# Two expert layers and a long convolution on one core: the combination moved into the experts' block, another order of work in the convolution

## The edit

It has four parts. The combination's programs are appended to the experts' block, behind one semaphore that ScalarE raises when all rows are stored; the gathered rows lie where the ring was. After layer 0, VectorE no longer scales the whole rows: it makes a diagonal 128x128 matrix of inverse roots, TensorE multiplies `h` by it, and the gain is applied where the products leave PSUM. Products with the identity, whose results nobody reads, are put into TensorE's program in the routing and in the combination. In the convolution the signal's spectrum of order 0 starts ahead of the filters' spectrum, the layer norm is split up, and the conformer's output product goes between the inverses of order 1.

```diff
+        def make_diagonal(dve, t):
+            r = rows_of(t)
+            dve.wait_ge(s_root, t + 1)
+            dve_chain.link(dve, dve.reciprocal(inv_root[0:r, t:t + 1], root[0:r, t:t + 1]))
+            dve.tensor_scalar(xn[0:r, t, D - P:D - P + r], ident[0:r, 0:r], inv_root[0:r, t:t + 1], None, ALU.mult).then_inc(s_xn, 1)
+        def turn_scaled(pe, t):
...
+                    last = pe.matmul(ps[:, bank + half, c * P:c * P + r], hc[:, 4 * half + c, :], xn[0:r, t, D - P:D - P + r],
+                                     start=True, stop=True)
+        def scale_half(dve, yT, t, half):
...
+            dve.tensor_tensor(yT[:, 4 * half:4 * half + 4, time_cols(t)], turned(2 * t % 8 + half, t),
+                              gcol[:, 4 * half:4 * half + 4].unsqueeze(2).to_broadcast([P, 4, r]), ALU.mult).then_inc((s_low, s_high)[half], 1)
+        def scale_low(act, yT, t):
...
+            for c in range(4):
+                last = act.mul(yT[:, c, time_cols(t)], src[:, c, :], gcol[:, c:c + 1])
+        def keep_busy(pe, count, bank):
+            for _ in range(count):
+                pe.matmul(ps[:, bank, :], ident[:, :], ident[:, :].unsqueeze(1).to_broadcast([P, 4, P]), start=True, stop=True)
...
             def route_tensor(pe):
+                keep_busy(pe, 5, SPARE_BANK)
                 pe.wait_ge(s_M, 1)
...
                 last.then_inc(s_nt, 1)
+                keep_busy(pe, 1, SPARE_BANK)
                 pe.wait_ge(s_mine, 1)
...
                         bases(pe)
+                        keep_busy(pe, 3, SPARE_BANK)
                         turn_pair(pe, 0)
...
+                        act.sem_inc(s_all, 1)
+                        combine_scalar(act)
...
+            def gpsimd(pool):
+                pool.wait_ge(s_all, 1)
+                for n in range(2 * tiles):
...
+            def vector(dve):
+                for t in range(tiles + 2):
+                    if t < tiles:
+                        add_rows(dve, t)
+                    if 1 <= t <= tiles:
+                        make_diagonal(dve, t - 1)
+                    if t >= 2:
+                        scale_half(dve, yT, t - 2, 1)
...
+            def tensor(pe):
...
+                        keep_busy(pe, 2 if t else 8, 2 * t % 8)
+                        turn_scaled(pe, t)
...
                         turn_z(pe, 0)
+                        filters(pe, 0, 1)
+                        filters(pe, 0, 2)
+                        pe.wait_ge(s_tables, 16 * 6)
+                        pe.wait_ge(s_mu, 1)
+                        z_spectrum(pe, 0, (0, 1))
+                        pe.wait_ge(s_zero, 1)
+                        filter_spectrum(pe, 0)
+                        z_spectrum(pe, 0, (2, 3))
+                        pe.wait_ge(s_cx, 2)
                         pe.wait_ge(s_sq, 1)
                         channel_sums(pe, sq, s_s2)
-                        filters(pe, 0, 1)
-                        pe.wait_ge(s_wc, 16 * HYC)
                         pe.wait_ge(s_ms, 1)
-                        pe.wait_ge(s_out, HYC)
-                        for j in range(2):
-                            conformer_out(pe, j)
-                        filters(pe, 0, 2)
-                        for j in range(2, JOBS):
-                            conformer_out(pe, j)
...
-                        filter_spectrum(pe, 0)
-                        z_spectrum(pe, 0)
+                        z_spectrum(pe, 0, (4,))
                         for c in range(HYC):
                             if c < FT:
                                 filters(pe, 1, c)
                             inverse(pe, 0, c)
                         filter_spectrum(pe, 1)
                         turn_z(pe, 1)
-                        z_spectrum(pe, 1)
+                        for group in ((0, 1), (2, 3), (4,)):
+                            z_spectrum(pe, 1, group)
+                        pe.wait_ge(s_wc, 16 * HYC)
+                        pe.wait_ge(s_out, HYC)
+                        pe.wait_ge(s_cx, FC + 2)
                         for c in range(HYC):
+                            if c < HYC - 1:
+                                conformer_out(pe, 2 * c)
+                                conformer_out(pe, 2 * c + 1)
                             inverse(pe, 1, c)
+                        conformer_out(pe, JOBS - 2)
+                        conformer_out(pe, JOBS - 1)
```

More of the change, by code:

```diff
@@ L211, in load_column_gain, with load_column_factors @@
             sp.dma_start(gcol[:, :], gain[0:1, :].rearrange("o (q c) -> (o q) c", c=KC)).then_inc(s_router, 16)
+        def load_column_factors(sp, gain):
+            sp.dma_start(gcol[:, :], gain[0:1, :].rearrange("o (q c) -> (o q) c", c=KC)).then_inc(s_gain, 16)
+        def make_diagonal(dve, t):
[4 more added lines that the diff above has]
+        def turn_scaled(pe, t):
+            r, bank = rows_of(t), 2 * t % 8
+            pe.wait_ge(s_xn, t + 1)
+            hc = h[0:r, t, :].rearrange("p (q c) -> p c q", c=KC)
+            for half in range(2):
+                for c in range(4):
+                    last = pe.matmul(ps[:, bank + half, c * P:c * P + r], hc[:, 4 * half + c, :], xn[0:r, t, D - P:D - P + r],
+                                     start=True, stop=True)
+                last.then_inc(s_turned, 1)
+        def scale_half(dve, yT, t, half):
+            r = rows_of(t)
+            if t == 0:
+                dve.wait_ge(s_gain, 16)
+            dve.wait_ge(s_turned, 2 * t + 1 + half)
+            dve.tensor_tensor(yT[:, 4 * half:4 * half + 4, time_cols(t)], turned(2 * t % 8 + half, t),
+                              gcol[:, 4 * half:4 * half + 4].unsqueeze(2).to_broadcast([P, 4, r]), ALU.mult).then_inc((s_low, s_high)[half], 1)
+        def scale_low(act, yT, t):
+            src = turned(2 * t % 8, t)
+            if t == 0:
+                act.wait_ge(s_gain, 16)
+            act.wait_ge(s_turned, 2 * t + 1)
+            for c in range(4):
+                last = act.mul(yT[:, c, time_cols(t)], src[:, c, :], gcol[:, c:c + 1])
+            last.then_inc(s_low, 1)
         def scale_router(dve, L, wr):
@@ L439, in moe_sems, with moe_phase @@
             return [sem_again("moe_" + n) for n in names]
-        def moe_phase(L, ring, scope, tiles, bank):
+        def moe_phase(L, ring, scope, tiles, bank, combination):
             ring.place(scope, RING - EARLY)
@@ L451, in moe_phase, with combination_parts @@
                                    xgT[:, :, :, :].rearrange("p a c n -> p (a c n)"), fresh, xg, s_x)
-                return expert_phase(L, moe_sems, al, ring, tiles, xgT, xg, s_x, tail)
+                def combination_parts(s_all):
+                    inner.close()
+                    scope.close()
+                    return combination(s_all)
+                return expert_phase(L, moe_sems, al, ring, tiles, xgT, xg, s_x, tail, combination_parts)
         def gather(pool, p, xg, s_x):
@@ L680, in route_phase, with expert_phase @@
                                                                    s_mine, s_list, s_idx, s_fresh, s_tiles)
-        def expert_phase(L, sems, al, ring, tiles, xgT, xg, s_x, tail):
+        def expert_phase(L, sems, al, ring, tiles, xgT, xg, s_x, tail, combination_parts):
             tag = f"m{L}_"
@@ L957, in _ @@
                                 copy_y(dve, NE + j, 0)
[L958 to L1028, removed]
-            clear_norm()
@@ new lines, in _, with combination, sync, add_rows @@
+                        combine_vector(dve)
+            clear(*moe_sems("rows_added"))
+            clear_norm()
+            return (s_all, *s_w13, *s_w2, *s_xe, *s_ye, s_tx, s_txc, s_ab, s_sg, s_hd, s_th, s_thc, s_y, s_yd, s_ew, s_ex, s_eo, s_rows, s_turning, *tail_sems)
+        def combination(L, tiles, gain, xn, yg, gbc, s_all, yT=None, also=(), store=None):
+            s_add, = moe_sems("rows_added")
+            s_g = moe_sems(*(f"gather{n}" for n in range(2 * tiles)))
+            def sync(sp):
+                if yT is None:
+                    sp.wait_ge(s_all, 1)
+                    load_gain(sp, gbc, gain)
+                else:
+                    load_column_factors(sp, gain)
+                if also:
+                    sp.wait_ge(s_g[2 * tiles - 3], 16 * (L + 1))
+                for dst, src, done in also:
+                    sp.dma_start(dst, src).then_inc(done, 16)
+                if store is not None:
+                    s_out = sem("output_stored")
+                    for t in range(tiles):
+                        sp.wait_ge(s_xn, t + 1)
+                        sp.dma_start(store[0, P * t:P * t + P, :], xn[:, t, :]).then_inc(s_out, 16)
+                    sp.wait_ge(s_out, 16 * tiles)
+            def gpsimd(pool):
+                pool.wait_ge(s_all, 1)
+                for n in range(2 * tiles):
+                    t, k = divmod(n, 2)
+                    r = rows_of(t)
+                    pool.indirect_dma_start(yg[0:r, n, :], None, ys[:, :],
```

(134 more changed lines are left out.)

86 lines of the change are left out of this document (37 added, 49 removed).

## What the kernel has to compute

```python
for layer in range(DEPTH):
    y = rmsnorm(h, norm_mix[layer])
    y = latent_neighbourhood_mixer(...) if layer % 2 == 0 else hyena_conformer_mixer(...)
    h = h + y
    h = h + hierarchical_moe(rmsnorm(h, norm_ffn[layer]), ...)     # top 2 of 32 experts for each row
h = rmsnorm(h, norm_final)

# hyena_conformer_mixer
k_freq = rfft(hyena_filters(...))                                  # filters of two orders
for o in range(2):
    z = gates[o] * fft_long_conv(z, k_freq[:, o], hy_bias[o])      # spectrum, product, inverse
c = depthwise_conv(a * sigmoid(g), dw_w, dw_b)                     # conformer branch
c = silu(layernorm(c, ln_g, ln_b))
return concatenate([z, c]) @ w_out
```

## Where the time went without the edit

| | |
|---|---|
| time, median of 3 | 1427.81 us (1424.15 to 1429.16) |
| profiled execution, its own time | 1426.67 us |
| its span | 1424.5 us |
| granted TensorE clock over the span | 0.923 |
| PE busy | 1189.3 us (83%) |
| DVE busy | 561.7 us (39%) |
| DMA of weights and all else | 299.48 MB, mean 210 GB/s |

### One profiled run, no edit

How to read it: one execution, slowest core, us unless ns; L and a number is a source line. 1 busy time by engine, 2 the same in 40 slices (tenths; PEclk the granted TensorE clock), 3 DMA queues, 4 the chain that set the end, 5 groups by cost and what they waited for, 6 DMA issues and landing times. The chain is left out here.

```text
span 1424.5 us, 16251 instructions
## 1 busy us (share of the span) xinstructions
PE 1189.3 (83%) x6394; PEld 764.5 (54%) x6394; DVE 561.7 (39%) x1062; ACT 270.6 (19%) x510; POOL 215.5 (15%) x264
## 2 busy tenths in 40 slices
PE   6999899779879997782899987979889699988870
PEld 5784566445555654441688863335355565545430
DVE  2301376642232221114468977059063422211114
ACT  3000454521111111002221223101202111100101
POOL 1110011200042221113000002022010322211102
PEclk9999899989969999996799998999999699999995
DMA  8300029627179999985322310000019699999955
GB/s 263 114 15 1 10 68 314 232 97 308 47 272 416 417 419 417 418 339 204 109 74 75 115 64 0 0 0 1 1 59 388 254 410 417 417 418 417 409 209 200
DMA packets 73593, 299.48 MB, mean 210 GB/s; under 512 B 30013, under 2 KB 30525, under 8 KB 47208
## 3 DMA queue, kind: packets, MB, share of 16 engines
q1 hardware_dynamic: 58728, 272.36, 49.3%
q0 software_dynamic: 14464, 25.49, 5.0%
q10 hardware_dynamic: 320, 0.52, 0.2%
HBM read 291.27 MB, written 48.96 MB: 239 GB/s over the span
## 5 line engine op out<-in xcount | busy, mean ns | idle before, releaser
L724 PE MATMUL ps<-m_w,m_xgT 128*64 128x256 f32 x1056 | 254.3, 396 | 42.6 <-DMA m_w<-in_moe_w 38.8
L725 PE MATMUL ps<-m_w,m_xgT 128*64 128x256 f32 x1056 | 255.0, 398 | 0.0
L724 PEld LDWEIGHTS ps<-m_w,m_xgT 128*64 128x64 f32 x1056 | 148.5, 143 | 141.0 <-issue 83.2
L725 PEld LDWEIGHTS ps<-m_w,m_xgT 128*64 128x64 f32 x1056 | 148.9, 144 | 0.0
L1817 PE MATMUL ps<-yT_c,c_w 128*128 128x264 f32 x640 | 148.0, 396 | 0.6 <-PEq L970 0.6
L742 PE MATMUL ps<-m_w,m_hT 128*64 128x512 f32 x264 | 126.3, 601 | 16.9 <-issue 15.5
L1817 PEld LDWEIGHTS ps<-yT_c,c_w 128*128 128x128 f32 x640 | 124.8, 196 | 23.8 <-issue 1.8
L743 PE MATMUL ps<-m_w,m_hT 128*64 128x512 f32 x264 | 127.4, 605 | 0.0
L806 POOL DMA_INDIRECT ys_rows<-rows,m_y_rows x64 | 63.6, 993 | 353.8 <-DVE rows L772 353.8
L768 DVE COPY m_hT<-ps 128x128 f32<-128x128 f32 x66 | 19.2, 291 | 240.5 <-PE ps L734 240.5
L755 ACT ACTIVATE m_sg<-ps 64x256 f32<-64x256 f32 x66 | 24.8, 375 | 385.0 <-PE ps L725 385.0
(11 more groups left out here) (343 smaller groups left out, 1675.2 us busy)
## 6 DMA issues: line engine op xcount, KB each, us to landing
m_w<-in_moe_w SPq DMA_DIRECT2D x198, 1024.0 KB, 25.8
ys_rows<-in_zeros SPq DMA_DIRECT2D x24, 512.0 KB, 23.7
c_w<-in_wc SPq DMA_DIRECT2D x20, 512.0 KB, 3.5
a_w<-in_wa SPq DMA_DIRECT2D x13, 512.0 KB, 5.2
xs_rows<-in_zeros SPq DMA_DIRECT2D x8, 512.0 KB, 8.3
qkT<-in_a_w_out SPq DMA_DIRECT2D x8, 512.0 KB, 24.6
xt_rows<-rows SPq DMA_DIRECT2D x8, 512.0 KB, 4.4
h<-in_x SPq DMA_DIRECT2D x4, 512.0 KB, 6.2
```

The costliest lines, as they stand in the source:

```text
L724: pe.matmul(ps[C, bank, 0:HID], x[:, c, :], w1[r][:, c, :], start=c == 0, stop=c == KC - 1)
L725: last = pe.matmul(ps[UP, bank, 0:HID], x[:, c, :], w3[r][:, c, :], start=c == 0, stop=c == KC - 1)
```

## Measured

New time over old: 0.9931, so faster.

| | before | changed |
|---|---|---|
| time, median of 7 | 1429.16 us (1423.16 to 1434.19) | 1419.01 us (1416.41 to 1420.35) |
| ratio | | 0.9931, 95% interval 0.9911 to 0.9950 |
| profiled execution, its own time | 1426.67 us | 1417.03 us |
| its span | 1424.5 us | 1414.8 us |
| granted TensorE clock over the span | 0.923 | 0.954 |

The kernel became faster by 0.7% (by the ratio some 9.9 us). The forecast was 1405 us, 23 us less than before, with 1417 us as its upper bound.

A forecast was written before the change was run, and what follows sets the result against it. The prediction took the kernel, where the change acts, to be bound by chains of waits between engines, not one engine's work. Savings of 4 + 5 + 10 + 5 = 24 us, a little held back, gave 1405 us, range 1392 to 1417 us.

The forecast's parts named there:

- VectorE sets the pace of the combination: Combination after layer 0: replacing VectorE's 1.28 us tile scaling by a 128x128 product, estimated at 0.2 us, saves 5 us over five tiles.
- cost nothing while TensorE waits anyway: Identity products: they fill TensorE's idle time for free, five of them covering only some 2 us of a 7 us gap.
- The term of 5 us: Identity products keeping TensorE's clock up: 5 us saved over both routings and the convolution's start, of up to 7 us a layer.
- the danger that the forecast named as its other side: Identity products delay the routing's chain, some 3 us a layer; order 0's spectra stall over 10 us; near 1435 us; slower 0.03.
- Joining the blocks: After each layer's last store: without the experts' block's end about 2 us is saved, 4 us in all.
- The convolution: Convolution's new order: TensorE's waits of 9.7 and 4 us go, new ones of 2.6 and some 1.4 us come; net 10 us.

## Afterwards

### Why the prediction had the direction but less than half of the gain

**The outcome.** The 9.9 us are what is left of three gains when a loss in layer 0's combination is taken off. Joining the combinations to the experts' block brought 4.3 us (that part alone on the kernel before: 1422.97 us beside 1428.11). The identity products in the routings brought 5 to 7 us (without them 1424.87 us, ratio 0.9980 instead of 0.9931). The convolution's new order brought 10 to 13 us (with the old order 1429.62 us, ratio 1.0020). Turning the rows by diagonals, together with the identity products beside it, cost 4 us by the ratios and 7.6 us in that stretch of the traces: with the rows scaled and transposed as before, everything else as changed, the kernel took 1413.05 us (0.9902), and the combination 34.0 us instead of 41.5. Each term that is a difference of ratios is uncertain by some 3 to 5 us either way. The three gains are larger than that; the loss isn't, and rests on the traces. By the ratios the terms add to some 20 us, twice the whole. By the stages of single executions they add to 12.6 us, and the stretch ahead of the first routing was 3.3 us longer, which leaves 9.3 us.

**The step that failed: "VectorE sets the pace of the combination", so the diagonal saves 5 us.** It did set the pace before (4.6 us a tile), and the diagonal does take it only 0.29 us where the scaling took 1.28. But the forecast priced the new product only on the engine that it relieves, and put its cost on TensorE, and that of the identity products ahead of it, at nothing. On TensorE eight transposes are 8 records of 1.97 us in all, at half the clock (0.50 granted). Eight float32 products are 16 records, and take 3.84 us at the full clock. With 1.88 us of identity products ahead of them TensorE needed 5.4 us a tile, and became the pace. The combination grew from 37.2 to 41.5 us although its first gather came 4.8 us sooner. That is 9 us lost on that stretch, where 5 were to be won. By the traces that is as much as the whole miss of 13 us. By the ratios it is some 9 us of it, 4 lost and 5 not won, and the rest isn't placed.

**Why a product takes so long.** The weights are every eighth column of `h`, and such a load takes 335 ns, at a granted clock of 0.63 as at 1.00. When the same product took neighbouring columns (which permutes its result, so that only this stretch counts), the load took 192 ns and a tile 2.05 us, TensorE waited for VectorE again, and VectorE's pace was 3.6 us a tile. Counted from the first gather to the projection, the combination took 38.9 us in the changed kernel, 31.9 us without its identity products, and 27.4 us without them and with neighbouring columns; with the old transposes in the joined block it took 31.2 us, and 29.9 us in another kernel that had them. So the identity products were the larger part of the loss, 7 us, and the stride of the weights the other, 4.5 us. With neither, the diagonal saved 2.4 to 3.7 us against the transposes, half or more of the 5 us forecast; with the stride alone it saved nothing. In the kernel's time, leaving the identity products of the combination out gave 1415.43 us (0.9914 instead of 0.9931), a gain no larger than the uncertainty.

The Trainium skill, "Advanced Engine Details and Errata", section SBUF Cachelines, has lines of 16 bytes in SBUF and a penalty where each access meets another line; the stride here is 32 bytes, and by that rule the traces agree for the products. They don't for the transposes of the same strided rows, whose loads have a median of 190 ns in the output phases. The Trainium skill, "TensorE: Matmul & The Clock Gate", section LDWEIGHTS, lets the load's time follow the number of columns alone; 335 and 192 ns for 128 columns each speak against it for a strided float32 operand, and the measurement decides. Why strided products pay and strided transposes don't stays open.

**That the identity products "cost nothing while TensorE waits anyway"** nearly held in the routings and failed in the combination. One identity product is two records, so five took 4.5 to 6.9 us and not some 2. In the 7 us wait ahead of the routing that was a help: they filled most of it, and the routing's first product took 0.54 us instead of 0.90. In layer 0 the clock then stayed mostly up (0.89 granted over the routing). In layer 1 it fell again in mid-routing (0.56 granted over the routing), and the three products ahead of the first transposes brought it back. In both layers the first expert ran at 0.38 us a record nearly from its start, where without them it began at 0.63. In layer 0 its first part took 3.6 us instead of 6.5, and the way to the last store was 3.5 us shorter, so the gain wasn't lost later. The term of 5 us was sized well, though for a wrong reason.

The routing itself became no shorter (14.8 and 16.7 us beside 15.4 and 16.3). Part of why is the danger that the forecast named as its other side: in layer 1 the three identity products took 5.49 us and ended after the gathered rows had come, which held the transposes up by 0.4 to 0.9 us against two kernels without such products. In the profile of the kernel with the old transposes, whose routing is the same program, it was 2 us in layer 0 (a routing of 16.8 us instead of 14.8). In the combination they stood ahead of each turn in TensorE's program, and there TensorE no longer waited.

**Joining the blocks** was forecast at 2 us a layer. It gave 4.4 us in layer 0 and 1.2 us at the end in the trace of that part alone, and 4.3 us by the ratio; the sum was about right, its split wasn't. The landing of the last store, put at about 4 us, took as little as 2.7 us.

**The convolution** was forecast at 10 us: waits of 9.7 and 4 us were to go, and new ones of 2.6 and 1.4 us to come. The trace followed that layout: both waits vanished, and the new ones of 2.5 and 1.4 us came. The block itself gave 7.3 to 8.0 us, as the clock dipped after the new waits (8.83 us for a group that takes 7.1). In two of three profiles with the old order the next phase began at the low clock and was 1.7 us longer; in that of the kernel before it wasn't (45.14 us, beside 45.13 in the changed one). By the ratios the new order gave 12.7 us; what lies above the stages isn't placed.

**What stays open.** The stretch ahead of the routing, whose program the change doesn't touch, is 3.3 us longer in the changed kernel's profile, and 2.5 to 6.5 us in those of the six experiments. In the changed kernel a part of it is the routing's logits at the low clock (3.50 us for 16 records instead of 1.95); with the old transposes these take 1.95 us, and the stretch is 3.8 us longer all the same. Whether the profiled execution of before was a lucky one or the stretch is really longer wasn't tried. Nor was the combination run with neighbouring columns and its identity products together, so their 7 us is what they cost beside strided weights.

### What to carry to other kernels

Work moved from one engine to another has to be priced on both: write down the pace of each engine for one tile, before and after, and the largest is the new pace. A float32 product isn't a transpose: here it had twice the records, and paid for weights that weren't neighbouring elements. When two profiles are compared over a stretch that begins with a transfer, count from where the transfer has landed; 1.9 us of landing would here have made the stride look like the larger cause. Products that only keep the clock up belong where TensorE's next work is known to come later than they end, and never between two steps of a chain that it paces.

### What the runs showed of the hardware

- A weight load of 128 float32 columns takes 190 ns at the full clock when they are neighbours and 335 ns when they lie 32 bytes apart. The strided one is no longer at a granted clock of 0.63 than at 1.00. Transposes with the same stride load in 190 ns.
- A float32 product is two records in the trace, a transpose one; counting records as products halves a cost.
- After 7 us of idling the routing's products ran at the half clock (0.50 granted) for some 20 us, into the first expert. With the idle time cut to 0.6 us before the first product it took 0.54 us instead of 0.90, and in the first expert the granted clock was 1.00.
- A wait of 2.8 us ahead of the same four records was followed by the full clock in one execution (1.96 us) and by the half clock at first in another (2.61 us).
